# A chunk-causal hybrid layer on eight cores: the distance table loaded as one stretch per token, and the taps of the feed-forward convolution dealt out differently between ACT and DVE

## The chip, the cores and the metric

The kernel runs on the 8 cores of one Trainium2 chip. Every core computes 64 of the 512 tokens and reads all the weights, so the cores do the same work and exchange nothing. The metric is the device time in microseconds (us) of the slowest core; lower is better. A profiled execution has its own time, and its span runs from the first to the last instruction of the slowest core.

## What is computed

```
h = rms_norm(x);  proj = h @ w_in            # conv B, C, x | q, k, v | mem q | 3 gates
y_conv = (B * causal_dwconv3(C * x_c)) @ w_br_conv
scores = q.k * HD**-0.5 + rel_bias[t5_buckets(key - query)]   # window of 2 chunks of 64, 8 heads, sinks
y_attn = softmax(scores) @ v @ w_br_attn
y_mem  = softmax(mq.mk) @ mv @ w_br_mem      # 256 memory tokens, 4 heads of 128
x = x + (sig(gA)*y_conv + sig(gB)*y_attn + sig(gM)*y_mem) @ w_o
up = causal_dwconv3(rms_norm(x) @ w_up) + b  # 2 x 2816 features: g | v
x = x + (silu(g) * v) @ w_down
```

Widths: model 1024, feed-forward 2816, memory 256 tokens, one layer, float32 throughout.

## The kernel before

**Tiling.** A core works on its 64 tokens and 2 of the halo, T = 66, and on 192 keys. Weights come in pieces of 128x2048 floats (1 MB), each four or eight blocks of 128 input features by 512 or fewer columns. Most pieces are split into two terms, w_hi (ACT rounds the piece, L734) and w_lo (DVE takes piece minus w_hi, L984). TensorE multiplies three pairs of terms (L470, L471, L472); some pieces are used whole (L483, L698), without a split, at a slower kind of matmul. The result is token by column in a bank of PSUM; ACT or DVE scales it into `tok`, and TensorE transposes it to feature by token (`turn`, L507).

**What sets the order.** Each engine's order is written out by hand. SP loads pieces into 7 slots of `stage`; the load of a piece waits for the w_lo of the piece 7 before it (L401). w_hi and w_lo have 4 slots: ACT's split waits for TensorE to be done with the piece 4 splits before (L733).

**The distance table.** The bias of a score depends on key minus query. TensorE multiplies the table out to one row per head of 257 values (L540), DVE copies it (L1057), ACT writes it to memory on its own DMA queue (L779, 8 KB) and reads it back (L792) so that partition t holds, for each of 8 heads, the 192 values that start at t: 66 x 8 runs of 192 floats. DVE waits for it (L1092), adds the mask to the table read backwards (L1095, three instructions), splits the first piece of `mq`, adds the scores (L1105), and takes the maximum (L1114 to L1117). ACT then applies the exponential (L806). On DVE follow: the split of the second piece of `mq`, the squares of `mk` (L1022, L1023), the reciprocal, the normed `mk` (L1029), the splits of `conv 0` and of `conv 1`, first piece.

**TensorE meanwhile** does, in this order: `mk` (two pieces), the scores (L577), `mv`, `mq` piece 0, `mq` piece 1 (needs its w_lo), the transposes of `mk` (L507, 128x128 x8; they need the normed `mk`), `conv 0` piece 0 (needs its w_lo), the turn of `mq`, and so on.

**Up and down.** Up runs in 11 chunks of 4 blocks of 128 features: two of g, two of v. The turned chunk lies in a bank as 4 blocks of 66 tokens. A three-tap convolution over tokens follows. `last_tap` on ACT (L882) computes newest tap and bias for the two g blocks; `value_tap` on DVE (L1264) waits for ACT and does the same for the two v blocks; `other_tap` on DVE (L1273) adds the two older taps, one instruction per block and tap. `silu` on ACT (L889) and the product on POOL (L949) follow one chunk later. Of the last chunk (10) `value_tap` stands behind the split for down step 1, the taps behind the splits for steps 3 and 4, and `silu` behind ACT's split for step 5. The last pieces of down are used whole (L698), then the halves are folded (L715) and added (L1305).

Of the kernel before, what the change touches and what calls it, by code (L numbers as in the profile page):

```python
# [17 lines left out]
P = 128  # L18
# [3 lines left out]
HD, NH, NKV, MH, MHD = 64, 8, 2, 4, 128  # L22
# [3 lines left out]
FB = FF // P  # L26
# [6 lines left out]
OWN = SEQ // CORES  # L33
HALO = TAPS - 1
T = OWN + HALO
TK = 3 * CHUNK
Q0 = TK - T
TC, C0 = T + HALO, Q0 - HALO
TILES = ((0, P), (P, TK))
REL = TK + T - 1  # L40
QB = 4
# [10 lines left out]
UP_CHUNKS = FB // 2  # L52
# [11 lines left out]
PARAM_AT, PARAMS = {}, P + T  # L64
# [120 lines left out]
BANK = {name: i % 8 for i, name in enumerate(BANKED)}  # L185
# [19 lines left out]
def trunk(nc, x_in, mem_in, tables_in, rows_in, rel_in, w_q, w_kv, w_mk, w_mq, w_mv, w_conv, w_gate,  # L205
          w_branch, w_o, w_up, w_down, out):
    f32, f32r = mybir.dt.float32, mybir.dt.float32r
    ALU, ACT, AX = mybir.AluOpType, mybir.ActivationFunctionType, mybir.AxisListType

    rel_dram = nc.dram_tensor("distance_bias_dram", (NH, REL), f32, kind="Internal").ap()  # L210
    ctx = ExitStack()
    with ctx:
        def sb(name, shape, dt=f32):
            return ctx.enter_context(nc.sbuf_tensor(name, shape, dt))
# [21 lines left out]
        params = sb("params", [P, PARAMS])  # L236
# [30 lines left out]
        cut = cutter(sb("inputs", [P, 2 * D + 2 * NKV * GQA * T + COLS]))  # L267
# [19 lines left out]
        kv_tok, mv_t = cut(2, 2 * KV), cut(2, COLS)  # L287
        mqT, mkT = cut(MH, T), cut(MH, MEM)
        bias, probs = cut(NH, TK, parts=T, back=attention_width - QB * TC - 2 * QB * T - 2 * NH * TK), cut(NH, TK, parts=T)
        rel_flip = probs  # L290
        junk = cut(D, back=attention_width - QB * TC - 2 * QB * T - NH * TK)
        rel_row = cut(REL, parts=NH, back=attention_width - QB * TC - 2 * QB * T - 2 * NH * TK)
        rel_sb = cut(NH + REL, parts=BUCKETS)
# [2 lines left out]
        conv_cx, conv_u, a_conv = cut(QB, TC), cut(QB, T), cut(QB, T)  # L296
        k_n = cut(2, KV, back=attention_width - QB * T)
        act_pair = sb("act_pair", [P, FB, 2 * OWN], f32r)
        up_t, act, y = sb("up_t", [P, 3, 4, OWN]), sb("act", [P, 2, 2, 2 * OWN]), sb("y", [T, D])

        def param(name, c=0):
            a = PARAM_AT[name] + c
            return params[:, a:a + 1]

        def stats(name, parts=P):
            a, b = STAT_AT[name]
# [14 lines left out]
        def blocks(name, width, count=QB):  # L321
            return bank[BANK[name]][:, 0:count * width].rearrange("p (a c) -> p a c", c=width)
# [398 lines left out]
        def _(act_):  # L721
# [64 lines left out]
            for t in range(2):  # L786
# [2 lines left out]
            split_to("mk", "piece", 0)  # L789
            act_.wait_ge(relvec_out, 16)  # L790
            act_.wait_ge(squares, 4)
            act_.dma_start(rel_flip, bass.AP(tensor=rel_dram.tensor, offset=0, ap=[[1, T], [REL, NH], [1, TK]]))\  # L792
                .then_inc(relflip_in, 16)
            split_to("mk", "piece", 1)
            act_.wait_ge(pe_done, DONE[("kv",)])
# [80 lines left out]
            def last_tap(i):  # L876
                act_.wait_ge(pe_done, DONE[("up", i)])
                if i >= 3:
                    act_.wait_ge(act_ready, i - 2)
                for c in range(2):  # L880
                    feature = 2 * i + c
                    ins = nc.scalar.activation(up_t[:, i % 3, c, :], blocks(("up", i), T)[:, c, HALO:T], ACT.Identity,  # L882
                                               bias=param("ffn_bias", feature),
                                               scale=param("ffn_taps", HALO * 2 * FB + feature))
                ins.then_inc(tap_ready, 1)
# [83 lines left out]
        def _(dve):  # L969
# [3 lines left out]
            def then(ins):  # L973

                chain[0] += 1
                ins.then_inc(dve_chain, 1)
                dve.wait_ge(dve_chain, chain[0])
# [279 lines left out]
                .then_inc(scale_ready, 1)  # L1257


            def value_tap(i):  # L1260
                dve.wait_ge(tap_ready, i + 1)
                for c in (2, 3):
                    feature = FB + 2 * i + c % 2
                    ins = nc.vector.tensor_scalar(up_t[:, i % 3, c, :], blocks(("up", i), T)[:, c, HALO:T],  # L1264
                                                  param("ffn_taps", HALO * 2 * FB + feature), param("ffn_bias", feature),
                                                  ALU.mult, ALU.add)
                then(ins)

            def other_tap(i, tap):
                for c in range(4):  # L1270
                    feature = c // 2 * FB + 2 * i + c % 2
                    t = up_t[:, i % 3, c, :]
                    ins = nc.vector.scalar_tensor_tensor(out=t, in0=blocks(("up", i), T)[:, c, tap:tap + OWN],  # L1273
                                                         scalar=param("ffn_taps", tap * 2 * FB + feature), in1=t,
                                                         op0=ALU.mult, op1=ALU.add)
                if tap:
                    then(ins)
                else:
                    ins.then_inc(taken[BANK[("up", i)]], 1)

            for i in range(UP_CHUNKS):
                split_past("up", i, "piece", 1, lead=3)
                if i >= 1:
                    value_tap(i - 1)
                    other_tap(i - 1, 1)
                    other_tap(i - 1, 0)
            for j in range(len(DOWN)):
                split_past("down", "piece", j, lead=3)

                if j == 1:  # L1290
                    value_tap(UP_CHUNKS - 1)
                if j == 3:
                    other_tap(UP_CHUNKS - 1, 1)
                if j == 4:
                    other_tap(UP_CHUNKS - 1, 0)


            dve.wait_ge(pe_done, DONE[("down", 1)])
# [112 lines left out]
```

## Time and profile before

| what | value |
|---|---|
| time, 2 runs | 289.72 us median (289.31 to 290.13) |
| the profiled execution's own time | 288.99 us |
| its span, slowest core (core 3) | 287.1 us (cores: 284.9 to 287.1) |
| PE busy | 261.6 us, 91% |
| DVE busy | 212.7 us, 74%, 294 instructions |
| ACT busy | 164.5 us, 57%, 203 instructions |
| POOL busy | 32.3 us, 11% |
| DMA | 12471 packets, 76.42 MB, mean 266 GB/s |

PE is TensorE's matmul, DVE VectorE, ACT ScalarE, POOL GpSimd, SP the engine that issues the weight loads. Times in rows are us from the span's start; L numbers are lines of the kernel. `[x <-Y]` behind a row is idle time of the engine just before it and what ended it. PEclk is the granted clock of TensorE as a share of full speed.

### The profile page before, as it was taken

To read this page: it belongs to the slowest core of one execution; us is meant where nothing else is said; L and a number is where in the kernel's file an instruction comes from. 1 tells how busy PE (TensorE), PEld (TensorE's weight loads), DVE (VectorE), ACT (ScalarE), POOL (GpSimd) and SP (SyncE) were. 2 spreads that over 40 slices of the span, in tenths; PEclk is the share of its full clock that TensorE was granted. 3 is DMA by queue.
4 is the path that set the end of the run, shared out by engine and by line. 5 is a ranking of instruction groups with operands and counts; after the bars stand their busy time and mean duration, and the time that the engine had idled before them with its cause. 6 is when DMAs were issued, how large, how long until landed. Compare 5 with 4: busy or idle time off the path is not lost.

```text
span 287.1 us, 3026 instructions; the slowest of 8 cores (284.9 to 287.1 us)
## 1 busy us (share of the span) xinstructions
PE 261.6 (91%) x1076; PEld 157.5 (55%) x1076; DVE 212.7 (74%) x294; ACT 164.5 (57%) x203; POOL 32.3 (11%) x45
## 2 busy tenths in 40 slices
PE   0799799973899999999999999999999999996894
PEld 0338577841566466766666665646464645474552
DVE  0318770697998977777759998886878787999932
ACT  2407754039567838576657787374656565787410
POOL 0000510006042000000000000101111111125100
PEclk9999899999598888888888888888888888999999
DMA  6999999744299797969996999729797979899901
GB/s 140 266 370 329 341 342 328 284 154 147 72 329 325 219 357 248 291 232 316 321 308 241 291 328 332 265 81 325 259 330 256 336 252 328 285 333 287 325 36 39
DMA packets 12471, 76.42 MB, mean 266 GB/s; under 512 B 1390, under 2 KB 2408, under 8 KB 4008
## 3 DMA queue, kind: packets, MB, share of 16 engines
q1 hardware_dynamic: 11632, 75.50, 78.9%
q10 hardware_dynamic: 824, 0.72, 1.0%
q8 instruction: 9, 0.15, 0.2%
q14 instruction: 6, 0.05, 0.1%
HBM read 75.95 MB, written 0.27 MB: 265 GB/s over the span
## 4 chain that ended last, share of the span: by engine, by line
PE 67%; DVE 16%; DMA 12%; issue 2%; ACT 2%; POOL 1%; SPq 0%; ACTq 0%; DVEq 0%
PE bank L470 16%; PE bank L472 16%; PE bank L471 16%; PE bank L483 11%; DMA attention<-distance_bias_dram 8%; DVE w_lo L984 7%; PE bank L507 3%; DMA stage<-w_q_dram 3%; PE bank L698 2%; DVE up_t L1273 2%; DVE inputs L1029 1%; PE bank L621 1%; DVE attention L1105 1%; ACT attention L744 1%; DVE attention L1001 1%
## 5 line engine op out<-in xcount | busy, mean ns | idle before, releaser
L984 DVE TENSOR_TENSOR w_lo<-stage,w_hi 128x2048 fp32r<-128x2048 f32 (+1 forms) x62 | 138.1, 2250 | 8.1 <-ACT w_hi L734 7.9
L734 ACT ACTIVATE w_hi<-stage 128x2048 fp32r<-128x2048 f32 (+1 forms) x62 | 114.8, 1868 | 13.9 <-PE bank L472 10.3
L470 PE MATMUL bank<-w_hi,h_hi 128*66 128x512 f32 (+1 forms) x180 | 80.4, 447 | 2.3 <-DVE w_lo L984 2.3
L472 PE MATMUL bank<-w_hi,h_lo 128*66 128x512 f32 (+1 forms) x180 | 77.3, 430 | 0.0
L471 PE MATMUL bank<-w_lo,h_hi 128*66 128x512 f32 (+1 forms) x180 | 77.3, 429 | 0.0
L470 PEld LDWEIGHTS bank<-w_hi,h_hi 128*66 128x66 f32 (+1 forms) x180 | 27.7, 154 | 21.3 <-issue 3.0
L472 PEld LDWEIGHTS bank<-w_hi,h_lo 128*66 128x66 f32 (+1 forms) x180 | 27.6, 154 | 19.1 <-issue 0.4
L471 PEld LDWEIGHTS bank<-w_lo,h_hi 128*66 128x66 f32 (+1 forms) x180 | 27.8, 154 | 16.9 <-issue 1.6
L752 ACT ACTIVATE tok<-bank,stat 66x512 f32<-66x512 f32 x14 | 9.6, 684 | 40.1 <-PE bank L483 20.1
L483 PE MATMUL bank<-stage,h_f 128*66 128x512 f32 x56 | 31.4, 714 | 1.1 <-DMA stage<-w_q_dram 1.1
L920 POOL TENSOR_TENSOR stat<-stat,neg_half 128x2 f32<-128x2 f32 (+3 forms) x7 | 11.0, 1583 | 161.2 <-DVE stat L1017 161.2
L1273 DVE SCALAR_TENSOR_TENSOR up_t<-bank,params,up_t 128x64 f32<-128x64 f32 x88 | 18.9, 277 | 0.7
L706 PE MATMUL bank<-w_hi,act_pair 128*128 128x512 f32 x38 | 15.7, 413 | 3.6 <-DVE w_lo L984 3.5
L483 PEld LDWEIGHTS bank<-stage,h_f 128*66 128x66 f32 x56 | 8.6, 164 | 18.0 <-issue 16.9
L1264 DVE TENSOR_SCALAR up_t<-bank,params 128x64 f32<-128x64 f32 x22 | 6.5, 339 | 11.8 <-ACT up_t L882 11.8
L507 PEld LDWEIGHTS bank<-params,tok 66*128 66x128 f32 (+1 forms) x108 | 11.7, 151 | 6.4 <-issue 1.1
L470 PE MATMUL bank<-w_hi,mem_hi 128*128 128x512 f32 x32 | 13.6, 425 | 1.6 <-DVE w_lo L984 1.6
L707 PE MATMUL bank<-w_lo,act_pair 128*128 128x512 f32 x38 | 15.0, 394 | 0.0
L949 POOL TENSOR_TENSOR act<-up_t 128x128 f32<-128x128 f32 x11 | 6.9, 630 | 71.0 <-ACT up_t L889 71.0
L472 PE MATMUL bank<-w_hi,mem_lo 128*128 128x512 f32 x32 | 13.2, 414 | 0.0
L471 PE MATMUL bank<-w_lo,mem_hi 128*128 128x512 f32 x32 | 13.2, 412 | 0.0
L507 PE MATMUL bank<-params,tok 66*128 66x66 f32 (+1 forms) x108 | 11.9, 239 | 0.0
(127 smaller groups left out, 224.7 us busy)
## 6 DMA issues: line engine op xcount, KB each, us to landing
stage<-w_up_dram SPq DMA_DIRECT2D x22, 1024.0 KB, 7.1
stage<-w_gate_dram SPq DMA_DIRECT2D x12, 1024.0 KB, 7.0
stage<-w_down_dram SPq DMA_DIRECT2D x8, 1024.0 KB, 11.7
stage<-w_conv_dram SPq DMA_DIRECT2D x6, 1024.0 KB, 17.1
stage<-w_branch_dram SPq DMA_DIRECT2D x6, 1024.0 KB, 7.0
stage<-w_o_dram SPq DMA_DIRECT2D x4, 1024.0 KB, 7.4
stage<-w_down_dram SPq DMA_DIRECT2D x5, 512.0 KB, 10.3
stage<-w_q_dram SPq DMA_DIRECT2D x4, 512.0 KB, 11.7
```

The source lines that it names most:

```text
L470: nc.tensor.matmul(dst, x_hi, hi, start=first, stop=False)
L471: nc.tensor.matmul(dst, x_hi, lo, start=False, stop=False)
L472: return nc.tensor.matmul(dst, x_lo, hi, start=False, stop=last)
L483: last = nc.tensor.matmul(ps[0:x_f.shape[2], :], x_f[:, kk, :], w[:, k * COLS:(k + 1) * COLS], start=(kk == 0), stop=(kk == of * count - 1))
L507: last = nc.tensor.transpose(ps[0:width, c * rows_:(c + 1) * rows_], src, ident[0:rows_, 0:rows_])
L706: nc.tensor.matmul(down[half][:, :], act_pair[:, b, :], hi[:, at_k], start=(b == 0), stop=False)
L707: last = nc.tensor.matmul(down[half][:, :], act_pair[:, b, :], lo[:, at_k], start=False, stop=False)
L734: nc.scalar.activation(w_hi[:, s % SPLIT_SLOTS, 0:WIDTH[PIECES[n]]], staged(n), ACT.Copy).then_inc(hi_ready, 1)
L752: nc.scalar.activation(dst, src, ACT.Copy, scale=scale).then_inc(taken[BANK[name]], 1)
L920: nc.gpsimd.tensor_tensor(s, s, neg_half[:, 0:s.shape[1]], ALU.pow).then_inc(root_ready, 1)
L984: nc.vector.tensor_tensor(w_lo[:, s % SPLIT_SLOTS, part], staged(PIECES.index(SPLITS[s])), w_hi[:, s % SPLIT_SLOTS, part].bitcast(f32), AL ...
L1273: ins = nc.vector.scalar_tensor_tensor(out=t, in0=blocks(("up", i), T)[:, c, tap:tap + OWN], scalar=param("ffn_taps", tap * 2 * FB + featu ...
```

## The change

Two independent parts.

**The table.** ACT's DMA now reads, for each of 66 tokens, one stretch of 1991 floats (7 x 257 + 192) that starts at t, with the heads 257 apart in it, in place of 8 runs of 192. It needs a larger area, which reaches into the slot that the third memory tile uses, so ACT also waits for that tile's split (`gain_split`). DVE reads the table with a head stride of 257; its three instructions have the same sizes.

**The taps.** ACT computes newest tap and bias of all four blocks (four instructions in place of two). DVE multiplies the four blocks by the weights of tap 1 and of tap 0 with one instruction each (the weight of each block read with step zero along the tokens), adds the two products, and adds the sum to ACT's result: 4 instructions of 128x256 in place of 10 of 128x64. DVE still waits for ACT's `tap_ready` first. A new tile `taps` holds the products.

```diff
-        rel_flip = probs
+        FLIP = (NH - 1) * REL + TK
+        rel_flip = cut(NH, REL, parts=T, back=attention_width - QB * TC - 2 * QB * T - NH * TK)
+        rel_window = attention[0:T, attention_width - QB * TC - 2 * QB * T - NH * TK:][:, 0:FLIP]
...
+        taps = sb("taps", [P, 4, 4, OWN])
...
+        def tap_weights(i, tap):
+
+            a = PARAM_AT["ffn_taps"] + tap * 2 * FB
+            return params[:, a:a + 2 * FB].rearrange("p (h b) -> p h b", h=2)[:, :, 2 * i:2 * i + 2].unsqueeze(3)\
+                .broadcast_to([P, 2, 2, OWN])
...
             act_.wait_ge(squares, 4)
-            act_.dma_start(rel_flip, bass.AP(tensor=rel_dram.tensor, offset=0, ap=[[1, T], [REL, NH], [1, TK]]))\
+            act_.wait_ge(gain_split, MEM_INPUTS[2] - len(X_INPUTS) + 1)
+
+            act_.dma_start(rel_window, bass.AP(tensor=rel_dram.tensor, offset=0, ap=[[1, T], [1, FLIP]]))\
                 .then_inc(relflip_in, 16)
...
-                for c in range(2):
-                    feature = 2 * i + c
+                for c in range(4):
+                    feature = c // 2 * FB + 2 * i + c % 2
...
-            def value_tap(i):
+            def four(t):
+
+                return t.rearrange("p (h b) c -> p h b c", h=2)
+
+            def early_taps(i):
                 dve.wait_ge(tap_ready, i + 1)
-                for c in (2, 3):
-                    feature = FB + 2 * i + c % 2
-                    ins = nc.vector.tensor_scalar(up_t[:, i % 3, c, :], blocks(("up", i), T)[:, c, HALO:T],
-                                                  param("ffn_taps", HALO * 2 * FB + feature), param("ffn_bias", feature),
-                                                  ALU.mult, ALU.add)
+                for tap in (1, 0):
+                    ins = nc.vector.tensor_tensor(four(taps[:, i % 2 * 2 + tap, :, :]), four(blocks(("up", i), T)[:, :, tap:tap + OWN]),
+                                                  tap_weights(i, tap), ALU.mult)
                 then(ins)
-
-            def other_tap(i, tap):
-                for c in range(4):
-                    feature = c // 2 * FB + 2 * i + c % 2
-                    t = up_t[:, i % 3, c, :]
-                    ins = nc.vector.scalar_tensor_tensor(out=t, in0=blocks(("up", i), T)[:, c, tap:tap + OWN],
-                                                         scalar=param("ffn_taps", tap * 2 * FB + feature), in1=t,
-                                                         op0=ALU.mult, op1=ALU.add)
...
+                then(nc.vector.tensor_tensor(taps[:, i % 2 * 2, :, :], taps[:, i % 2 * 2, :, :], taps[:, i % 2 * 2 + 1, :, :], ALU.add))
+
+            def add_taps(i):
+                nc.vector.tensor_tensor(up_t[:, i % 3, :, :], up_t[:, i % 3, :, :], taps[:, i % 2 * 2, :, :], ALU.add)\
+                    .then_inc(taken[BANK[("up", i)]], 1)
...
                 if j == 1:
-                    value_tap(UP_CHUNKS - 1)
+                    early_taps(UP_CHUNKS - 1)
                 if j == 3:
-                    other_tap(UP_CHUNKS - 1, 1)
-                if j == 4:
-                    other_tap(UP_CHUNKS - 1, 0)
+                    add_taps(UP_CHUNKS - 1)
```

Where `...` stands, lines are left out; in the loop over the chunks `value_tap` and the two `other_tap` become `early_taps` and `add_taps` at the same place.

DVE's order at the end of the program, before: behind chunk 9 come the splits and the taps of chunk 10 (`w_lo` rows are splits, `up_t` rows are taps).

```order
L1264 TENSOR_SCALAR up_t<-bank,params 128x64 x2
L1273 SCALAR_TENSOR_TENSOR up_t<-bank,params,up_t 128x64 x8
L984 TENSOR_TENSOR w_lo<-stage,w_hi 128x2048 x2
L1264 TENSOR_SCALAR up_t<-bank,params 128x64 x2
L984 TENSOR_TENSOR w_lo<-stage,w_hi 128x2048 x2
L1273 SCALAR_TENSOR_TENSOR up_t<-bank,params,up_t 128x64 x4
L984 TENSOR_TENSOR w_lo<-stage,w_hi 128x2048
L1273 SCALAR_TENSOR_TENSOR up_t<-bank,params,up_t 128x64 x4
L984 TENSOR_TENSOR w_lo<-stage,w_hi 128x1024 x3
```

The same place on DVE in the changed kernel (its line numbers are 11 higher for the splits).

```order
L1278 TENSOR_TENSOR taps<-bank,params 128x256 x2
L1281 TENSOR_TENSOR taps<-taps 128x256
L1284 TENSOR_TENSOR up_t<-up_t,taps 128x256
L995 TENSOR_TENSOR w_lo<-stage,w_hi 128x2048 x2
L1278 TENSOR_TENSOR taps<-bank,params 128x256 x2
L1281 TENSOR_TENSOR taps<-taps 128x256
L995 TENSOR_TENSOR w_lo<-stage,w_hi 128x2048 x2
L1284 TENSOR_TENSOR up_t<-up_t,taps 128x256
L995 TENSOR_TENSOR w_lo<-stage,w_hi 128x2048
L995 TENSOR_TENSOR w_lo<-stage,w_hi 128x1024 x3
```

Chunk 10 is now finished one split earlier. On ACT, at the same place, from the result of chunk 10 on, the changed kernel has:

```order
L761 ACTIVATE tok<-bank,stat 66x512
L893 ACTIVATE up_t<-bank,params 128x64 x4
L900 ACTIVATE up_t<-up_t 128x128
L743 ACTIVATE w_hi<-stage 128x2048
L893 ACTIVATE up_t<-bank,params 128x64 x4
L743 ACTIVATE w_hi<-stage 128x2048
L900 ACTIVATE up_t<-up_t 128x128
L743 ACTIVATE w_hi<-stage 128x2048 x3
L743 ACTIVATE w_hi<-stage 128x1024
L900 ACTIVATE up_t<-up_t 128x128
L743 ACTIVATE w_hi<-stage 128x1024 x2
```

Before, the order is the same with x2 in place of x4 (L893 is L882 there): nothing moved, two instructions a chunk were added.

## Rows read from the trace of the kernel before

**Rows 1.** Chain that ended last, in order of time: start, us, what
```profile
28.40 24.32 DMA attention<-distance_bias_dram
...
72.80 2.21 DVE w_lo L984
```

**Rows 2.** Timeline of DVE: start, us, instruction, idle before and its releaser
```profile
41.12 0.40 DVE L1035 TENSOR_SCALAR attention<-bank,params 128x192 f32<-128x192 f32 x1
52.74 1.89 DVE L1095 TENSOR_TENSOR attention<-attention,rows 66x528 f32<-66x528 f32 x3 [11.22 <-DMA attention<-distance_bias_dram]
```

**Rows 3.** Timeline of PE, from the second piece of mq on
```profile
64.30 0.45 PE L470 MATMUL bank<-w_hi,h_hi 128*66 128x512 f32 x1 [1.98 <-DVE w_lo L984]
...
66.89 0.40 PE L472 MATMUL bank<-w_hi,h_lo 128*66 128x512 f32 x1
72.85 1.97 PE L507 MATMUL bank<-params,inputs 128*128 128x128 f32 x8 [5.57 <-DVE inputs L1029]
75.14 0.67 PE L470 MATMUL bank<-w_hi,h_hi 128*68 128x512 f32 x1 [0.33 <-DVE w_lo L984]
...
79.07 0.41 PE L507 MATMUL bank<-params,tok 66*128 66x66 f32 x4
```

**Rows 4.** DMA in 28 to 53 us: packets by queue; and issues, median us to landing
```profile
DMA packets 1640, 8.47 MB, mean 339 GB/s; under 512 B 129, under 2 KB 657, under 8 KB 657
...
q10 hardware_dynamic: 539, 0.41, 6.0%
```

**Rows 5.** DMA of the whole program: packets; issues with KB each, median us to landing
```profile
DMA packets 12471, 76.42 MB, mean 266 GB/s; under 512 B 1390, under 2 KB 2408, under 8 KB 4008
...
stage<-w_mq_dram SPq DMA_DIRECT2D x2, 1024.0 KB, 19.8
...
params<-tables_dram ACTq DMA_DIRECT2D x1, 217.5 KB, 6.8
```

**Rows 6.** Timeline of ACT: the split of the second piece of mv
```profile
35.88 1.92 ACT L734 ACTIVATE w_hi<-stage 128x2048 fp32r<-128x2048 f32 x1 [1.45 <-DMA stage<-w_mv_dram]
```

**Rows 7.** Windows: us, PE, PEld, DVE, ACT, POOL busy, PEclk, DMA share, GB/s
```profile
36.00:57.00 21.00, 21.00 (x96) 16.45 (x95) 9.75 (x12) 6.79 (x5) 1.01 (x1) 0.99 0.95 321
...
72.00:84.00 12.00, 10.82 (x45) 6.96 (x46) 11.93 (x11) 7.05 (x7) 2.34 (x1) 0.77 0.56 192
84.00:243.00 159.00, 159.00 (x668) 92.06 (x667) 128.41 (x173) 101.70 (x125) 11.48 (x25) 0.81 0.84 283
246.00:273.00 27.00, 23.68 (x101) 15.95 (x100) 26.23 (x41) 19.09 (x22) 7.72 (x10) 1.00 0.93 309
```

**Rows 8.** Groups of DVE by shape: busy us, mean ns, idle before
```profile
L1029 DVE TENSOR_TENSOR inputs<-inputs,stat 128x512 f32<-128x512 f32 x2 | 3.8, 1954 | 1.4 <-POOL stat L920 1.4
...
L1221 DVE TENSOR_TENSOR merged<-merged,merge_tmp 128x264 f32<-128x264 f32 x4 | 1.7, 434 | 0.1
...
L1022 DVE TENSOR_TENSOR inputs<-inputs 128x512 f32<-128x512 f32 x2 | 1.4, 686 | 0.0
...
L1218 DVE TENSOR_TENSOR merged<-bank,sig 128x264 f32<-128x264 f32 x2 | 0.9, 426 | 0.0
```

**Rows 9.** Timeline of DVE in one chunk of up
```profile
206.74 0.60 DVE L1264 TENSOR_SCALAR up_t<-bank,params 128x64 f32<-128x64 f32 x2 [0.84 <-ACT up_t L882]
...
209.05 2.28 DVE L984 TENSOR_TENSOR w_lo<-stage,w_hi 128x2048 fp32r<-128x2048 f32 x1
```

**Rows 10.** Chain that ended last, in order of time, its last 43 us
```profile
248.15 0.69 ACT up_t L882 x2
...
255.65 0.52 DVE up_t L1264 x2
```

**Rows 11.** Timeline of ACT in the last pieces of down
```profile
253.95 0.69 ACT L882 ACTIVATE up_t<-bank,params 128x64 f32<-128x64 f32 x2
...
264.65 1.91 ACT L734 ACTIVATE w_hi<-stage 128x2048 fp32r<-128x2048 f32 x1 [1.19 <-DMA stage<-w_down_dram]
...
271.55 0.31 ACT L889 ACTIVATE up_t<-up_t 128x128 f32<-128x128 f32 x1 [3.52 <-DVE up_t L1273]
```

More of the change, by code:

```diff
@@ L1257, in _ @@
                 .then_inc(scale_ready, 1)
-            def value_tap(i):
+            def four(t):
+                return t.rearrange("p (h b) c -> p h b c", h=2)
+            def early_taps(i):
                 dve.wait_ge(tap_ready, i + 1)
-                for c in (2, 3):
-                    feature = FB + 2 * i + c % 2
-                    ins = nc.vector.tensor_scalar(up_t[:, i % 3, c, :], blocks(("up", i), T)[:, c, HALO:T],
-                                                  param("ffn_taps", HALO * 2 * FB + feature), param("ffn_bias", feature),
-                                                  ALU.mult, ALU.add)
-                then(ins)
-            def other_tap(i, tap):
-                for c in range(4):
-                    feature = c // 2 * FB + 2 * i + c % 2
-                    t = up_t[:, i % 3, c, :]
-                    ins = nc.vector.scalar_tensor_tensor(out=t, in0=blocks(("up", i), T)[:, c, tap:tap + OWN],
-                                                         scalar=param("ffn_taps", tap * 2 * FB + feature), in1=t,
-                                                         op0=ALU.mult, op1=ALU.add)
[L1276 to L1279, printed above, removed]
+                for tap in (1, 0):
+                    ins = nc.vector.tensor_tensor(four(taps[:, i % 2 * 2 + tap, :, :]), four(blocks(("up", i), T)[:, :, tap:tap + OWN]),
+                                                  tap_weights(i, tap), ALU.mult)
+                then(ins)
+                then(nc.vector.tensor_tensor(taps[:, i % 2 * 2, :, :], taps[:, i % 2 * 2, :, :], taps[:, i % 2 * 2 + 1, :, :], ALU.add))
+            def add_taps(i):
+                nc.vector.tensor_tensor(up_t[:, i % 3, :, :], up_t[:, i % 3, :, :], taps[:, i % 2 * 2, :, :], ALU.add)\
+                    .then_inc(taken[BANK[("up", i)]], 1)
             for i in range(UP_CHUNKS):
@@ L1283, in _ @@
                 if i >= 1:
-                    value_tap(i - 1)
-                    other_tap(i - 1, 1)
-                    other_tap(i - 1, 0)
+                    early_taps(i - 1)
+                    add_taps(i - 1)
             for j in range(len(DOWN)):
```

## The prediction

> **What bounds the kernel now.** Read the windows first: from 84 to 243 us TensorE is busy 159.00 of 159.00 us at a granted clock of 0.81, so there only less matmul would help [rows 7]. Idle time of TensorE lies ahead of 84 us and behind 246 us (23.68 busy of 27.00) [rows 7]. Then take the chain that ended last: it holds one transfer of 24.32 us, the distance table, issued at 28.40 [rows 1]. DVE's timeline shows what it holds up: DVE is through at 41.12 + 0.40 = 41.5 and sits idle 11.22 us until the table is there at 52.74 [rows 2]. TensorE's timeline shows the price: it works on through `mk`, `mv` and `mq` piece 0 until 64.30 - 1.98 = 62.3, and only then runs out: 1.98 us for a w_lo, 5.57 for the normed `mk`, 0.33 for the next w_lo [rows 3]. So the table's 11 us are worth about 8 us of idle TensorE, and the chain behind it, not the wait itself, is what to cost.
>
> **Part 1, the table.** In 28 to 53 us ACT's queue (q10) moves 539 packets [rows 4]; 66 x 8 = 528 of them are the table's runs, 768 bytes each. At 24.32 us that is 46 ns a packet, far more than 768 bytes cost at 339 GB/s (2.3 ns), while the weight queue keeps the engines at 339 GB/s [rows 4]: the small packets wait their turn behind weight packets. One stretch per token leaves 66 packets of 7,964 bytes. How long they take is not in the trace. From below: 66 x 46 ns = 3.0 us, if only the count matters. From above: 19.8 us, what a load of `mq`, 1 MB behind other weights, takes in the same stretch [rows 5]. The nearest row is the parameters' load on the same queue, 217.5 KB in 128 rows, 6.8 us beside weight loads [rows 5]; the table is now 525 KB, and 308 KB more at half of 339 GB/s is 1.8 us. I take 9 us: landing at 28.40 + 9 = 37.4, ahead of 41.5. The added wait for `gain_split` costs nothing: the third memory tile's split is done before the squares of `mem` for which ACT waits there anyway; without that cover it would be some tenths.
>
> The Trainium skill (DMA: Bandwidth & Descriptors, Anatomy of one DMA) has a fixed 2.0 us plus bytes over 436 GB/s for a transfer (measured on the path of another issuing engine). By it the table would take 2.9 us before and 3.2 after, and this part would bring nothing. The row says 24.32, so the measurement decides; the same page (Queues, rings and completion order) has each DMA engine go round between queues packet by packet, and with that rule the trace agrees.
>
> What is late next? The weights: 525 KB now come in one burst, 1.5 us of all engines at 339 GB/s. ACT already waits for `mv` until 35.88 [rows 6]; its second w_lo and DVE's 41.5 may slip by up to that. I let DVE start L1095 at 42.5 (bounds 41.5 and 43.1). From there the chain is as before: L1095 starts at 52.74, the normed `mk` is ready at 72.80 (20.06 later), the next w_lo at 75.01 (22.27 later) [rows 1, 2]. So they come at 62.6 and 64.8.
>
> TensorE then sets the pace. It is through with `mq` piece 0 at 62.3 as before. `mq` piece 1 takes 12 matmuls 0.235 apart (64.30 to 66.89 is 11 of them), 2.8 us: 65.1. The 8 transposes took 1.97 right after the idle time, when the clock had fallen; at full clock I put them at 1.1: 66.2 [rows 3]. `conv 0` piece 0 took 79.07 - 75.14 = 3.93, since the granted clock of that window is 0.77 (part of it at the lower level of 1.2 GHz after the idle time) [rows 3, 7]; at 2.4 GHz it is 2.8: 69.0 against 79.07. With the transposes at their old price it is 69.9. Gain 9.2 to 10.1; I take 9.8. DVE is ready 2.5 us ahead of the transposes and 1.4 ahead of `conv 0`, so a landing up to about 43 changes nothing; beyond that each us costs one. Behind 69 TensorE is never idle until 243, so all 9.8 us reach up and down.
>
> **Part 2, the taps, up to 243 us.** DVE per chunk before: 209.05 - 206.74 = 2.31 us [rows 9]. After: two products from PSUM at 0.43 (L1218, 128x264) and two sums in SBUF at 0.43 (L1221) [rows 8]; instructions overlap by some 0.08 where none waits, so 1.65. It saves 0.66. ACT's two more instructions cost half of 0.69 each, less overlap: 0.58 [rows 10, 11], and DVE, which waits for ACT there (0.84), starts 0.58 later [rows 9]. Both lie under TensorE's unbroken 159 us: worth 0.
>
> **Part 2 behind 246 us.** DVE is busy 26.23 of 27.00 us at full clock [rows 7], and the chain runs through it. Chunk 8: ACT's taps at 248.15 start the chain [rows 10], so 0.58 is lost and 0.66 won: 0.1. Chunk 9: DVE comes at 255.65, ACT is through at 253.95 + 0.69 + 0.58 = 255.2 [rows 10, 11]: 0.66 won. Chunk 10: 10 old instructions, 2.3 us, become 1.7: 0.6, and `silu`, for which ACT sat 3.52 us ahead of the last splits [rows 11], can go one split earlier. Sum 1.4 us and something for `silu`. But the weights of down also land just in time: ACT waited 1.19 for one [rows 11], at a DMA share of 0.93 [rows 7]. Bounds: 0 if the loads set the end, 2.0 if they don't matter. I take 1.0. If a DVE product or sum costs more than 0.6 this part turns to 0; it reads weights with step zero, of which L1218 shows nothing.
>
> The two sums read both inputs from SBUF. The Trainium skill (SBUF — State Buffer, Who interferes with whom) has such an instruction contend with a POOL instruction that reads SBUF. L1029 beside POOL took 1954 ns where L1022 of that size takes 686 [rows 8], which agrees; POOL's product of a chunk is near the taps in time. By it the two sums could cost up to three times as much, and part 2 would bring nothing, which is the bound 0 above.
>
> **Sum.** The profiled execution took 288.99, 287.1 of it span. 288.99 - 9.8 - 1.0 = 278.2. The median of the runs shown is 0.7 above it: 278.9.
>
> **Rivals.**
> - *The clock falls earlier.* In 36 to 57 us TensorE is fully busy at 0.99, but DVE only 9.75 of 21.00; in 72 to 84 DVE is busy 11.93 of 12.00, and from 84 the clock is 0.81 [rows 7]. With DVE no longer idle, the fall may come at 45 to 60 in place of 74. Each us of matmul then takes 1/0.81: up to 29 x 0.19 = 5.5 us, half of it likely: 281.6. Against it: nothing shows what it depends on. The Trainium skill (TensorE: Matmul & The Clock Gate) has the whole die at 1.95 GHz (0.81) once three of its cores run dense matmuls; by it the first dense stretch would already have been slow, which the 0.99 does not bear out.
> - *The clock's times stay* at 84 and 243 while the work moves forward: another 9.8/0.81 - 9.8 = 2.3 us of work done at full clock: 276.6.
> - *The table still comes late*, at the upper bound 28.40 + 19.8 = 48.2. DVE starts 4.5 us earlier, not 10.2; TensorE wins 4.4: 284.3. If not shorter at all: 288.7, no change.
> - *Slower.* The stretch of 7,964 bytes is cut into small pieces, 512 bytes say: 66 x 16 = 1,056 packets at 46 ns, 48.6 us, landing at 77.0: 24 us later, 289.7 + 24 - 1 = 313. It decides from 528 pieces on. Against it: the whole program moves 76.42 MB in 12471 packets, 6.1 KB each [rows 5], so the weights' rows of 8 KB go whole.
>
> **Numbers.** Forecast 0.62 (its own range 277 to 281), earlier fall 0.16, fixed times 0.08, table late 0.07, not shorter 0.03, slower 0.02, others 0.02. The range 276 to 283 takes in the first three, 0.86 of it, and leaves out the late table. A measurement of this kernel can tell 2%, 5.8 us, from no change: below 283.9 is faster. That takes the first three nearly whole: 0.87; same 0.11; slower 0.02.
>
> **What would show it.** The table lands before 43, and DVE has no wait at L1095; TensorE has no gap between the second piece of `mq` and `conv 0`, and its turn of `mq` starts near 69; no window there has a clock of 0.77; the taps of a chunk take 1.6 to 1.7 us on DVE and 1.27 on ACT; the last pieces of down start some 11 us earlier. Wrong if DVE still waits for the table, if the transposes wait for L1029 all the same, or if the span between the turn of `mq` and the first down piece grows.

## The result and the profile after

| what | before | after |
|---|---|---|
| time, median of the comparison | 289.4 us (10 executions, 288.24 to 293.56) | 262.25 us (11, 261.68 to 264.13) |
| ratio | | 0.9078 (0.9043 to 0.9112) |
| the profiled execution's own time | 288.99 us | 264.13 us |
| spans of its cores | 284.9 to 287.1 us | 258.2 to 262.3 us |

The change takes off 27.2 us where 10.8 were forecast, and the time lies outside the range. From the page of the profile after (core 7, its slowest), the busy times, the granted clock in 40 slices and the DMA (`...` marks rows left out):

```profile
span 262.3 us, 2981 instructions; the slowest of 8 cores (258.2 to 262.3 us)
PE 239.8 (91%) x1076; PEld 145.8 (56%) x1076; DVE 207.7 (79%) x228; ACT 170.9 (65%) x225; POOL 32.5 (12%) x45
...
PEclk9999995999999999999999999999999999999999
...
DMA packets 12009, 76.54 MB, mean 292 GB/s; under 512 B 1390, under 2 KB 1880, under 8 KB 3546
...
q10 hardware_dynamic: 362, 0.84, 1.3%
```

PEclk is the line to look at: the clock is at its upper level in every slice but one. Before, it stood at 0.81 for 159 us and more [rows 7]. The windows of core 3, the core that the rows of before are from, say the same in numbers (us; busy time and instructions of each engine; granted clock; DMA share; GB/s):

```profile
core 3: us, PE busy (x) PEld busy (x) DVE busy (x) ACT busy (x) POOL busy (x), PEclk, DMA share, GB/s
36.00:57.00 21.00, 21.00 (x95) 16.39 (x95) 19.40 (x30) 11.26 (x23) 1.01 (x1) 0.97 1.00 334
72.00:84.00 12.00, 12.00 (x69) 7.75 (x68) 11.40 (x13) 8.12 (x14) 4.87 (x2) 1.00 0.99 313
84.00:243.00 159.00, 153.88 (x711) 90.11 (x709) 141.25 (x140) 122.69 (x157) 17.03 (x33) 1.00 0.95 316
```

From 84 to 243 us TensorE now runs at 1.00 (2.4 GHz), and sits idle 5 us of it, which it did not before. The part ahead of 69 us, which the forecast was about, went nearly as it said. Core 3, DVE ahead of the table's first instruction, and ACT's issue of its load:

```profile
28.94 0.30 ACTq L803 DMA_DIRECT2D attention<-distance_bias_dram  x1
...
42.78 0.41 DVE L1046 TENSOR_SCALAR attention<-bank,params 128x192 f32<-128x192 f32 x1
43.11 1.88 DVE L1106 TENSOR_TENSOR attention<-attention,rows 66x528 f32<-66x528 f32 x3
```

DVE has no wait at L1106, where it had one of 11.22 us [rows 2]. TensorE of the same core runs from `mq` piece 1 through the transposes of `mk` and `conv 0` to the turn of `mq` with no idle time; before, it had 5.57 and 0.33 there [rows 3]:

```profile
65.27 0.39 PE L481 MATMUL bank<-w_hi,h_lo 128*66 128x512 f32 x1
65.51 1.03 PE L516 MATMUL bank<-params,inputs 128*128 128x128 f32 x8
66.30 0.47 PE L479 MATMUL bank<-w_hi,h_hi 128*68 128x512 f32 x1
...
69.16 0.41 PE L516 MATMUL bank<-params,tok 66*128 66x66 f32 x4
```

The taps of up, by form, core 3 from 160 to 232 us (busy, mean ns of one, idle time before them and its releaser):

```profile
L1278 DVE TENSOR_TENSOR taps<-bank,params 128x256 f32<-128x256 f32 x20 | 7.5, 419 | 6.7 <-ACT up_t L893 6.7
L1284 DVE TENSOR_TENSOR up_t<-up_t,taps 128x256 f32<-128x256 f32 x10 | 5.5, 552 | 0.3
L1281 DVE TENSOR_TENSOR taps<-taps 128x256 f32<-128x256 f32 x10 | 5.2, 524 | 0.3
```

A chunk keeps DVE busy for 2 x 0.419 + 0.552 + 0.524 = 1.9 us. From its first product to the split behind it takes 2.00 us (191.37 to 193.37), which is what compares with the 1.65 that were forecast and the 2.31 of before [rows 9]. The sums are what costs more. In the first chunk shown here no POOL instruction runs beside them; in the next one POOL is at work on the chunk before (three instructions, 179.35 to 180.76):

```profile
173.84 0.42 DVE L1281 TENSOR_TENSOR taps<-taps 128x256 f32<-128x256 f32 x1
174.29 0.42 DVE L1284 TENSOR_TENSOR up_t<-up_t,taps 128x256 f32<-128x256 f32 x1
...
179.90 0.56 DVE L1281 TENSOR_TENSOR taps<-taps 128x256 f32<-128x256 f32 x1
180.49 0.56 DVE L1284 TENSOR_TENSOR up_t<-up_t,taps 128x256 f32<-128x256 f32 x1
```

### The profile page after: what moved, and what is told of

Read it like the earlier page. It is cut to its first block, busy times and chain, and to the rows that moved or that the text cites. A ratio compares the mean times of both kernels' runs of the same rounds, so it can differ in the third digit from the quotient of the medians.

```text
span 262.3 us, 2981 instructions; the slowest of 8 cores (258.2 to 262.3 us)
## 1 busy us (share of the span) xinstructions
PE 239.8 (91%) x1076; PEld 145.8 (56%) x1076; DVE 207.7 (79%) x228; ACT 170.9 (65%) x225; POOL 32.5 (12%) x45
## 4 chain that ended last, share of the span: by engine, by line
PE 64%; DVE 13%; DMA 12%; issue 6%; ACT 4%; SPq 0%; ACTq 0%
PE bank L479 16%; PE bank L480 15%; PE bank L481 15%; DMA stage<-w_mv_dram 9%; DVE w_lo L995 9%; PE bank L492 8%; DMA stage<-w_q_dram 3%; PE bank L516 3%; ACT w_hi L743 2%; PE bank L707 2%; PE bank L715 1%; PE bank L630 1%; PE bank L716 1%; ACT up_t L893 1%; PE bank L586 1%
## 5 line engine op out<-in xcount | busy, mean ns | idle before, releaser
L479 PE MATMUL bank<-w_hi,h_hi 128*66 128x512 f32 (+1 forms) x180 | 73.7, 410 | 1.7 <-DVE h_lo L1235 1.4
L480 PE MATMUL bank<-w_lo,h_hi 128*66 128x512 f32 (+1 forms) x180 | 70.9, 394 | 0.0
L481 PE MATMUL bank<-w_hi,h_lo 128*66 128x512 f32 (+1 forms) x180 | 70.9, 394 | 0.0
L479 PEld LDWEIGHTS bank<-w_hi,h_hi 128*66 128x66 f32 (+1 forms) x180 | 24.7, 137 | 18.6 <-DVE h_lo L1235 1.8
L481 PEld LDWEIGHTS bank<-w_hi,h_lo 128*66 128x66 f32 (+1 forms) x180 | 24.6, 137 | 17.1
L480 PEld LDWEIGHTS bank<-w_lo,h_hi 128*66 128x66 f32 (+1 forms) x180 | 24.7, 137 | 15.0 <-issue 1.2
L492 PE MATMUL bank<-stage,h_f 128*66 128x512 f32 x56 | 27.1, 625 | 1.0 <-DMA stage<-w_q_dram 1.0
L761 ACT ACTIVATE tok<-bank,stat 66x512 f32<-66x512 f32 x14 | 9.6, 686 | 24.0 <-PE bank L492 11.9
L960 POOL TENSOR_TENSOR act<-up_t 128x128 f32<-128x128 f32 x11 | 8.4, 762 | 60.7 <-ACT up_t L900 60.7
L893 ACT ACTIVATE up_t<-bank,params 128x64 f32<-128x64 f32 x44 | 14.0, 398 | 0.0
L1278 DVE TENSOR_TENSOR taps<-bank,params 128x256 f32<-128x256 f32 x22 | 8.3, 418 | 5.6 <-ACT up_t L893 5.6
```

Source lines behind the costliest of these rows:

```text
L479: nc.tensor.matmul(dst, x_hi, hi, start=first, stop=False)
L480: nc.tensor.matmul(dst, x_hi, lo, start=False, stop=False)
L481: return nc.tensor.matmul(dst, x_lo, hi, start=False, stop=last)
L492: last = nc.tensor.matmul(ps[0:x_f.shape[2], :], x_f[:, kk, :], w[:, k * COLS:(k + 1) * COLS], start=(kk == 0), stop=(kk == of * count - 1))
L761: nc.scalar.activation(dst, src, ACT.Copy, scale=scale).then_inc(taken[BANK[name]], 1)
```

## Experiments

Three theories of why the 0.81 clock is gone. **G**: TensorE's stop of 5.6 us ahead of `conv 0`, with the dense start behind it, brings it down; the early table removes the stop. **S**: the late load of 528 small packets does it. **T**: the new taps keep the clock up. Two more theories: **W**, that the amount of dense work behind 84 us brings 0.81 whatever went ahead; and **P**, a narrower G, that a stop does it only at this place, ahead of `conv 0`.

### The cause of the clock, four kernels on one chip

All four ran in one job, with the kernel before at 289.25 us (286.90 to 290.22, 7 executions).

**table_only**: the kernel before with the table's edits alone. Of them the load is shown; the new layout of the area and the wait for `gain_split` go with it.

```diff
-            act_.dma_start(rel_flip, bass.AP(..., ap=[[1, T], [REL, NH], [1, TK]]))
+            act_.dma_start(rel_window, bass.AP(..., ap=[[1, T], [1, FLIP]]))
```

> The kernel before with the table's part of the change alone; the taps stay as they were (all four blocks on VectorE with ScalarE's part as before, a chunk of up 2.31 us of VectorE). Theory G (TensorE's gap before conv piece 0, 5.57 us in the kernel before, followed by a dense start, brings the granted clock down to 0.81): the gap is gone, so the clock stays at 1.00 from 84 to 243 us; the taps then bound up at 2.31 us a chunk where the changed kernel has 2.00, 22 chunks, so up to 7 us above the changed kernel's 262.3: 263 to 269 us. Theory S (the small packets of the late table bring it down): the same here, since the table is one stretch: 263 to 269. Theory T (ScalarE's and VectorE's new taps keep the clock up): 0.81 comes as before, the 9.8 us of the turn ahead are all there is: 279 us.

**taps_only**: the changed kernel with those edits taken back.

```diff
-            act_.dma_start(rel_window, bass.AP(..., ap=[[1, T], [1, FLIP]]))
+            act_.dma_start(rel_flip, bass.AP(..., ap=[[1, T], [REL, NH], [1, TK]]))
```

> The changed kernel with the table's part undone: the table loads in small pieces as before, the taps are the new ones. Theories G and S: TensorE has its 5 to 6 us gap before conv piece 0 again, the clock falls to 0.81 at 80 to 84 us and returns near 243 us; what the taps give is hidden under TensorE, but for about 1 us behind 246: 288 us. Theory T: the clock stays at 1.00: 289.4 less 159 x 0.19 x (what TensorE binds at full clock, about half), some 272 to 275 us.

Measured: table_only 263.21 us (262.74 to 263.74), taps_only 288.27 (286.46 to 289.66). So in this job the table alone takes off 26.0 us and the taps alone 1.0, less than the scatter of the times. T falls. (The expectation of table_only counts 22 chunks of up; there are 11.)

**filled_gap**: the kernel before, the stop filled with matmuls that nobody reads, the table as late as ever.

```diff
+            for _ in range(24):
+                nc.tensor.matmul(bank_for(("mkT", 0))[0:T, :], own_hi[:, 0, :],
+                                 mem_hi[:, 0:2, :].rearrange("p a c -> p (a c)"), start=True, stop=True)
             pe.wait_ge(mk_normed, 2)
```

> The kernel before with 24 extra matmuls of 128x256 (results unused) in front of TensorE's wait for the normed mk, so that its gap of 5.57 us is filled with work; the table stays late and in small pieces, and conv piece 0 still starts near 79 us. Theory G: without the gap the clock stays at 1.00 behind 84 us, and the time is that of the changed kernel, plus the 9.8 us of the late table, plus up to 7 us of the old taps: 272 to 279 us. Theory S, and theory W (the amount of dense work from 84 us on brings it down, whatever went ahead): the clock falls to 0.81 as before, 289 to 290 us.

**held_early_table**: the changed kernel, with the stop put back by work of DVE's.

```diff
             nc.vector.reciprocal(den, den).then_inc(recip, 1)
+            for _ in range(12):
+                then(nc.vector.tensor_tensor(squared, mk_tok[:, 0, :], mk_tok[:, 0, :], ALU.mult))
             dve.wait_ge(root_ready, ROOT["mk"])
```

> The changed kernel with 12 extra multiplications of 128x512 on VectorE (0.69 us each by the squares of mk, 8.2 us in all, results unused) ahead of its norming of mk: the table stays early, and TensorE waits for the normed mk some 5 to 6 us, as in the kernel before. Theory G: the clock falls to half in or behind the gap and then to 0.81 until near 243 us: 262.3 + 6 + 14 to 18 = 282 to 286 us. Theories S, T and W: no fall; only the delay itself, 267 to 270 us.

Measured: filled_gap 272.64 us (271.38 to 273.75), held_early_table 287.47 (286.74 to 288.55), 1.5 us above what G was expected to give. More work on TensorE made the kernel 16.6 us faster. The windows of filled_gap, core 3:

```profile
65.00:70.00 5.00, 4.97 (x12) 2.80 (x13) 3.38 (x8) 5.00 (x13) 1.97 (x2) 0.50 0.61 211
70.00:76.00 6.00, 6.00 (x25) 3.43 (x25) 6.00 (x4) 3.64 (x3) 2.38 (x1) 0.92 0.00 0
120.00:240.00 120.00, 117.67 (x538) 67.07 (x537) 107.66 (x154) 86.04 (x102) 11.91 (x28) 1.00 0.93 320
```

and of held_early_table, core 0:

```profile
65.00:70.00 5.00, 0.56 (x3) 0.56 (x4) 4.83 (x8) 0.00 (x0) 0.00 (x0) 0.62 0.00 0
84.00:120.00 36.00, 36.00 (x173) 22.36 (x172) 29.13 (x36) 25.06 (x35) 1.90 (x1) 0.81 0.89 283
120.00:240.00 120.00, 120.00 (x488) 67.83 (x486) 93.25 (x91) 80.75 (x106) 9.56 (x23) 0.81 0.82 289
```

In filled_gap the table is late, DMA stands still (70 to 76 us, share 0.00), and still 0.81 never comes: neither the small packets nor DMA's stop brings it alone. Shorter stops of TensorE remain in it, 1.3 to 3.5 us ahead of `mq` piece 1, and bring no 0.81 either. In held_early_table the table is early and 0.81 is there. S and W fall; G stands in both directions. What these runs can't part is the stop and the half clock (1.2 GHz) that goes with it: every core that got 0.81 had both, and of filled_gap's cores only core 3 had the half clock as long as they did, from 64 to 71 us.

But G is not the whole of it. taps_only's profile has both kinds of core in one execution. Core 0 and then core 5, TensorE at the transposes of `mk`, its windows from 84 us on, and its matmuls of 128x512 from 120 to 240 us:

```profile
71.34 1.97 PE L514 MATMUL bank<-params,inputs 128*128 128x128 f32 x8 [4.00 <-DVE inputs L1036]
...
84.00:120.00 36.00, 36.00 (x193) 22.32 (x192) 32.80 (x39) 26.34 (x35) 1.90 (x1) 1.00 0.94 310
120.00:240.00 120.00, 117.73 (x538) 67.44 (x537) 104.47 (x103) 91.67 (x125) 12.72 (x29) 1.00 0.95 317
L478 PE MATMUL bank<-w_lo,h_hi 128*66 128x512 f32 x121 | 47.7, 394 | 0.0
```

```profile
71.32 1.97 PE L514 MATMUL bank<-params,inputs 128*128 128x128 f32 x8 [5.56 <-DVE inputs L1036]
...
84.00:120.00 36.00, 36.00 (x173) 22.34 (x172) 30.71 (x37) 23.55 (x34) 1.89 (x1) 0.81 0.86 286
120.00:240.00 120.00, 120.00 (x485) 68.06 (x484) 92.17 (x87) 80.30 (x104) 8.41 (x20) 0.81 0.83 283
L478 PE MATMUL bank<-w_lo,h_hi 128*66 128x512 f32 x116 | 50.2, 433 | 0.0
```

Core 0 stopped for 1.6 us less, but that does not decide it. Cores 1, 3, 6 and 7 stood for 5.54 to 5.57 us, and in the kernel before core 4 got 0.81 behind a stop of 4.21. Core 1 of taps_only:

```profile
72.61 1.97 PE L514 MATMUL bank<-params,inputs 128*128 128x128 f32 x8 [5.57 <-DVE inputs L1036]
```

Only core 5 and core 4 got 0.81; those two ended at 283.8 and 284.7 us, the other six at 265.6 to 269.4. So after a stop 0.81 comes on some cores of an execution and not on others, and the slowest core sets the time as soon as it comes on any. Without the long stop (table_only, filled_gap) no core had it in any of the 8 executions. These rows also give its price: 485 matmuls in 120 us against 538, so 160 us at 0.81 lose 16 us. From 84 to 120 us, where TensorE is busy throughout on both cores, it is 173 against 193, 10% fewer; a matmul takes 433 ns in place of 394.

The same job also prices the two parts apart from the clock. Cores without 0.81 end at 269.4 us on average in the kernel before (24 of them), at 268.4 in taps_only (16) and at 259.8 in table_only (32): the table is worth 9.6 us of a core's span and the taps 1.0, with single cores up to 2.8 us from these averages.

### The part that needs no clock, and a further version

**after_2** is the changed kernel again; **k_first** is it with DVE's order changed, since core 7 of the profile after shows TensorE waiting 3.73 us for the normed `k`, which DVE makes behind a split that waits for ACT's, and that for `mv`'s load:

```profile
40.59 0.77 PE L575 MATMUL bank<-params,attention 128*128 128x128 f32 x2 [3.73 <-DVE attention L1040]
...
35.90 1.91 ACT L743 ACTIVATE w_hi<-stage 128x2048 fp32r<-128x2048 f32 x1 [3.44 <-DMA stage<-w_mv_dram]
```

```diff
-            split_to("mv", "piece", 0)
             dve.wait_ge(root_ready, ROOT["k"])
             ...                                  # the two products that norm k
+            split_to("mv", "piece", 0)
             split_to("mv", "piece", 1)
```

> The changed kernel, unaltered, beside the kernel before and k_first_5. If the clock stays at 1.00 in it: 262 us, with the kernel before at 289. If 0.81 comes and goes on every core whatever the kernel, as in the four jobs before: 8 to 10 us below the kernel before, the part of the change that needs no clock.

> The changed kernel with k normed ahead of the split of mv piece 0. One pair so far, both with 0.81 in stretches: 278.6 against 279.5 us. If what it saves (TensorE's wait for k, 0.6 to 3.7 us by core) reaches the end: 0.5 to 2 us below after_2. If not: equal within 0.5 us.

Measured in one job: before 288.61 us (11 executions, 273.40 to 289.65), after_2 262.57 (261.64 to 263.22), k_first_5 262.41 (261.87 to 262.49). The wait for `k` is gone and the time is the same. In after_2's profile it was 0.64 us on core 7, not 3.73. Where it went, TensorE on core 7 of k_first_5 (the first row is the scores, the second `conv 0` piece 0):

```profile
43.74 2.22 PE L586 MATMUL bank<-attention 64*66 64x192 f32 x16 [1.76 <-DVE attention L1046]
...
66.01 0.42 PE L479 MATMUL bank<-w_hi,h_hi 128*68 128x512 f32 x1 [1.20 <-DVE w_lo L995]
```

and the same place on core 7 of after_2:

```profile
65.73 0.42 PE L479 MATMUL bank<-w_hi,h_hi 128*68 128x512 f32 x1 [1.20 <-DVE w_lo L995]
```

The wait turned into a wait for the gained `kT`, which DVE makes behind both splits of `mv` as ever (at 43.27 us, 43.00 in after_2); `conv 0` waits for its split in both and starts no earlier on this core. No version was found that beats the changed kernel.

One of the 11 executions of the kernel before took 273.40 us, and in it no core showed 0.81. It is the nearest thing to the comparison that the forecast was about: 273.4 - 262.6 = 10.8 us. That this is 9.8 + 1.0 to the tenth is luck, as it is one execution. By cores of the same job: those of the kernel before without 0.81 end at 268.9 us on average (266.6 to 271.6), those with it at 285.8 (283.9 to 287.9), those of after_2 at 259.0 (257.4 to 261.3). So the whole change is worth 9.9 us of a core's span, and the clock 16.9 more.

### Other lengths and places of the stop

The following ran in four jobs on chips where 0.81 came and went on every core of some die in every kernel, the gap-free ones too. Their times hold only against the kernel before in the same job.

Lengths: the line of held_early_table with 8 or 24 multiplications for 12. Place: 26 repeats of a tap product in chunk 5 of up (**late_gap**; its stop ends at 218 to 221 us on cores 4 to 7 and at 231 to 234 on the others, not near 155 as I wrote), or the split of one piece of `gate` done six times (**mid_gap**):

```diff
+                    for _ in range(5 if s == 16 else 0):
+                        then(nc.vector.tensor_tensor(w_lo[:, s % SPLIT_SLOTS, part], staged(...),
+                                                     w_hi[:, s % SPLIT_SLOTS, part].bitcast(f32), ALU.subtract))
```

> As the held early table, but with 8 extra multiplications instead of 12: 5.5 us of VectorE in front of the norming of mk, and a gap of TensorE of 8 x 0.69 less the 2.9 us of slack, 2.6 us, ahead of conv piece 0. Theory G1 (any stop of this length brings the fall): 0.81 from about 80 us on and 285 us. Theory G2 (the stop has to be about as long as before's, and TensorE has stops of 1.9 to 3.7 us in kernels whose clock stays): no fall, 262.3 + 2.6 = 265 us. I hold G2 the likelier, 7 to 3.

> As the held early table, with 24 extra multiplications: 16.5 us of VectorE, a gap of TensorE of 13.6 us ahead of conv piece 0. If a long stop acts as the 5.5 us one does: 0.81 from 5 to 10 us behind the restart (near 90 us) on, and 287.5 + 8 = 295 us. If only stops of a middling length do it: 262.3 + 13.6 = 276 us. The first is the likelier, 7 to 3. It also shows the end of the low stretch: at 242 to 245 us if something in the kernel there ends it, some 10 us later (250 us) if it lasts 160 us from its start.

> The changed kernel with 26 repeats of one tap product (0.42 us each, 10.8 us of VectorE, the same values written again) in chunk 5 of up, near 155 us: TensorE runs out of split weights for about 5 us there, in the middle of dense work. Theory G (a stop of this length and the dense restart behind it bring the clock down wherever they stand): 0.81 from some 5 to 10 us behind the restart on; with up to 95 us of TensorE left, 262.3 + 5 + 10 to 19 = 277 to 286 us. Theory P (it needs the place: conv piece 0 with attention behind it, the first long dense stretch): no fall, 266 to 269 us. And the end: if the low stretch lasts 160 us, the clock stays low to the end of the kernel; if the end of up ends it, it comes back near 245.

> The changed kernel with VectorE's norming of k (two products, 0.48 us) moved ahead of its split of mv piece 0, for which it waits on ScalarE, which waits for mv's load (3.44 us in the changed kernel's profile, core 7). TensorE waits for k's norming 0.6 to 3.7 us there, by core. Without it: 0.5 to 3 us less on the slowest core, 259.5 to 262 us; 262 if the later loads of w_conv take it back, since the DMA queue's own rate then sets when mv, mq and conv arrive.

One job, kernel before 287.75 us: held_short 283.0, held_long 295.05, late_gap 288.19, k_first 279.96. Cores 0 to 3 had 0.81 in all of them, first at 25 to 53 us. On cores 4 to 7 held_short, with stops of 1.9 to 4.1 us, and held_long, with 13.5 to 15.9, had 0.81 for 15 us, from 82 and from 92 us on (cores 6 and 7 of held_long once more, from 239); late_gap, with a stop of 8.35 us, had none; k_first, with no stop there, had none at 82 or 92 but some near 185, 212 and 221 us. Neither theory of held_short forecast that. held_long came out at the 295 us of its first theory by luck: the cores that set its time had 0.81 before the stop.

> The changed kernel, unaltered, as a ruler for the runs of its own job: the job of held_short, held_long, late_gap and k_first ran where cores 0 to 3 showed 0.81 in every kernel, those without any gap too, and from 25 to 45 us on. Here each core of the changed kernel should end at 258 to 262 us at a clock of 0.98 to 1.00, the whole at 262 us, if cores 0 to 3 are undisturbed.

> The changed kernel with k normed ahead of the split of mv piece 0, once more, beside the changed kernel. In the job before, cores 4 to 7 ended at 257.1 to 264.5 us, and nothing could be said of the whole. If the wait of TensorE for k (3.7 us on core 7 in the changed kernel's profile, 0.6 to 2.9 on others) is all on the path of the slowest core: 0.5 to 3 us below the changed kernel. If the burst of loads sets the slowest core's time anyway: equal within 0.5 us.

> The changed kernel with VectorE's split of one piece of gate (about 105 us) done six times instead of once, 11.4 us extra with the same values: TensorE stands 5 to 9 us there, some 35 us behind the place of before's gap. Theory G (the stop and the dense restart, wherever they stand): 0.81 from 5 to 10 us behind the restart on, on at least two cores: 262 + 7 + 15 = 284 us. Theory P (the place ahead of conv matters, through the transfers that stop and start there with TensorE: 0.00 of the DMA share at 70 to 73 us in the kernel before): no fall, 268 to 271 us.

> The changed kernel with 26 repeats of a tap product in chunk 5 of up, once more. In the job before, TensorE stood 8.35 us, up to 218.9, on cores 4 to 7, showed half clock over it, and then 1.00 to the end: no fall to 0.81 on those four cores. Theory G: on at least two cores 0.81 from 225 us to the end of TensorE's work: 262 + 8 + 4 = 274 us or more. Theory P: none, 269 to 272 us.

One job, before 287.07 us: after_again 279.5, k_first_2 278.56, mid_gap 292.72, late_gap_2 288.0. There the change is worth 7.6 us, and the kernel after has 0.81 in stretches as well. late_gap_2 is the other case of late_gap: behind stops of 6.8 to 7.6 us that ended at 226 to 232 us, all eight cores had 0.81 from 238 to 243 us on. But after_again, without a stop, had it at that time on all eight too, so nothing follows.

> The changed kernel with VectorE's split of one piece of gate done six times instead of once, once more. In the job before, where 0.81 came and went on every core of every kernel, TensorE stood from 109 to 119 us. Where the changed kernel's clock stays at 1.00: by theory G, 0.81 from about 125 us to 245 us or beyond on at least two cores, and 262 + 10 + 15 = 287 us; by theory P (only the place ahead of conv does it) no 0.81, and 262 + 10 = 272 us.

> The changed kernel with k normed ahead of the split of mv piece 0, once more. Beside the changed kernel on one chip it took 278.6 against 279.5 us, both with 0.81 on all cores. At a clock of 1.00: 259.5 to 262 us, 0.5 to 2 us below the changed kernel's 262.3.

Before 285.67 us: mid_gap_2 290.04, k_first_3 277.11.

> The changed kernel with the split of one gate piece done six times (TensorE's stop of some 8 us near 110 us), a third time, since both jobs before ran where 0.81 came and went on every core of every kernel. In those, 0.81 stood 5 to 7 us behind this stop on all eight cores. At a clock of 1.00 elsewhere: theory G 0.81 from about 125 us on, 287 us; theory P none, 272 us.

> The changed kernel with k normed ahead of the split of mv piece 0. At a clock of 1.00: 259.5 to 262 us, against 262.3 of the changed kernel.

Before 280.57 us: mid_gap_3 285.44, k_first_4 270.74. Core 5 of the two, the same stretches (mid_gap_3 first, its stop ends at 114.4):

```profile
108.00:118.00 10.00, 3.56 (x17) 3.59 (x18) 9.93 (x7) 0.00 (x0) 0.00 (x0) 0.51 0.21 70
128.00:138.00 10.00, 10.00 (x46) 6.13 (x45) 8.04 (x5) 7.34 (x11) 0.00 (x0) 0.82 0.75 245
```

```profile
108.00:118.00 10.00, 10.00 (x50) 6.11 (x49) 9.01 (x6) 7.68 (x13) 0.00 (x0) 1.00 1.01 307
128.00:138.00 10.00, 10.00 (x56) 6.32 (x55) 6.84 (x7) 8.29 (x11) 0.00 (x0) 1.00 0.96 337
```

In mid_gap's three profiles TensorE stood 9.2 to 10.3 us, and 0.81 began 12 to 18 us behind the end of this stop on all 24 cores (5 to 12 us behind the return of the full clock, which is what the 5 to 7 us of the expectation count); six of the eight cores of k_first_4 stayed at 1.00 from 92 to 183 us. That speaks for G at another place, but it is seen only where 0.81 comes without a stop too, and four cores of late_gap speak the other way. Whether a stop elsewhere, or a shorter one, brings 0.81 where it does not come by itself stays open.

## Why the prediction was wrong, step by step

- **The table lands before DVE is through: right.** 9 us from the issue were forecast; it took 9.5 to 10.4 on seven cores. On core 7 the load was issued at 26.66; its 66 packets of 7,964 bytes ran from 30.6 to 38.5 us, 11.9 us in all. DVE never waited for it. It came at 43.11 on core 3, where the forecast was 42.5 with 43.1 as its bound; the eight cores lie between 42.05 and 44.20.
- **The burst delays the weights: right in kind, larger than forecast.** ACT waited for the two pieces of `mv` 3.6 to 5.4 us in all on each core after, and 0 to 2.8 before, some 3 us more where up to 1.5 were forecast; core 7, with 3.44 and 1.91, had the most. That core ended at 262.3 us, 2.8 behind the next, and is the slowest of the profile.
- **TensorE's chain to the turn of `mq`: right.** Transposes 1.03 (1.1 forecast), turn at 69.16 (69.0 forecast, 79.07 before [rows 3]). 79.07 - 69.16 = 9.9 us on core 3, and 9.9 is what the cores without 0.81 gained at their end, of which some 1.0 is the taps'. On core 7 the turn came at 72.02, behind the wait for `k`.
- **"Behind 69 TensorE is never idle until 243, so all 9.8 us reach up and down": this step failed.** It took the 0.81 of [rows 7] for a property of the stretch, as if the work moved under a given clock. In the job of the four kernels and in that of after_2, the low clock came only behind the very stop that the change removes: without that stop no core of table_only, filled_gap, after_2 or k_first_5 had it, and putting it back brought it back. At 1.00 a core ends 16.9 us earlier. So the term that the sum lacks is the clock, put at nothing without a case for it. The same error is in the rivals: one has the fall earlier, one has it at fixed times, none has it absent. They also take a us of matmul at 0.81 for 1/0.81, 23% more, where 10 to 12% was measured (433 ns against 394; 193 matmuls against 173 in the same 36 us). Nor did I ask what [rows 3] and [rows 7] show side by side: the long stop, half clock, restart at 72.85, and 0.81 from 84 on, some ten us behind the restart.
- **The Trainium skill** (TensorE: Matmul & The Clock Gate, Seeing it yourself) describes a peak-current limit that holds a whole die at 1.95 GHz while three of its cores run dense matmuls. I set it aside for the 0.99 from 36 to 57 us. The level agrees with the trace, 0.81. The rest differs here: in table_only, filled_gap and after_2 eight cores run dense from 84 to 243 us at 1.00, and in the kernel before two neighbouring cores of a die can have it and the other two not. The measurement decides. That it is a limit on current would fit a restart of many cores at once, but no run here shows that.
- **Part 2 under the unbroken 159 us is worth 0: right in its sum, wrong in its cover.** At 1.00 TensorE is no longer unbroken (153.88 of 159.00 busy). DVE's saving shrank from 0.66 to 0.31 us a chunk, since the sums took 0.52 and 0.55 in place of 0.43, and DVE waited 6.7 us in ten chunks for ACT's taps. The Trainium skill's rule on DVE and POOL (SBUF — State Buffer, Who interferes with whom), cited in the prediction, agrees with the rows: a sum took 0.42 us with no POOL instruction beside it and 0.56 with one, a factor of 1.3, not three.
- **Part 2 behind 246 us, 1.0: right in size, its place not shown.** taps_only against before in its job is 1.0 us, by time and by the cores without 0.81; table_only's 263.2 is 0.6 to 1.0 above the 262.3 and 262.6 of the whole change. Each is about the scatter, and no run shows how much of it falls behind 246 us.
- **The sum: 10.8 forecast, 27.2 measured.** Against the one execution of the kernel before without 0.81 it is 10.8, and by cores without 0.81 it is 9.9; the missing term is the clock's 16.9.

## What to carry to other kernels

Before a granted clock is put into a sum, look at what TensorE did ahead of its fall, and give the case in which it does not fall a chance of its own. A stop of TensorE can cost more than its length: here 5.6 us of stop cost some 16 us more behind it, and 24 matmuls that nobody reads won them back. And compare kernels in one job, with the clock of every core beside the time: on the chip of the four kernels, 25 minutes later, the same change was worth 7.6 us.

## What the runs showed of the hardware

- The granted clock falls to 0.81 on cores 0 and 1, 2 and 3, 4 and 5, or 6 and 7 together, never on one alone: in 29 executions with a stop ahead of `conv` (18 of the kernel before in the job of the four kernels and in that of after_2, 5 of taps_only, 6 of held_early_table), 116 pairs, each pair had it on both cores or on neither. The number of pairs was 0 to 4 an execution.
- Which pairs it takes is open, and so is whether the stop or the half clock that goes with it is what counts. In the profiles of before, taps_only and held_early_table the eight pairs that had it restarted (at the transposes of `mk`) 0.1 to 1.7 us apart, the four that had not 1.3, 2.3, 2.3 and 3.4. Each time is counted from its own core's first instruction, and the profiles do not show how far apart the cores begin. It would fit that a common restart counts; that was not tried.
- It began 8 to 13 us behind the restart and stayed for some 160 us (84 to 245 on core 3 before, 79 to 242 in held_early_table), with no stop ahead of its end.
- In the four jobs with other lengths and places of the stop it also came with none ahead, from 25 us on, in stretches of 4 to 157 us, often 15. One chip showed both behaviours 25 minutes apart.
- Beside the weight stream, 528 runs of 768 bytes took 23.2 to 23.8 us from the issue to their last packet in the profile before, and 66 of 7,964 bytes, 30% more data, 9.5 to 11.9 in the one after.
- A DVE sum of 128x256 with both inputs in SBUF took 0.42 us alone and 0.55 to 0.57 with POOL at work beside it.
